# Query products in token halves between the heads of a sliding-window attention

**Trace summary.** One profiled execution on the slowest core, in us unless ns is written; L12 is line 12 of the kernel. 1 busy time (PEld: TensorE's weight loads), 2 busy tenths in 40 slices (PEclk: granted clock), 3 DMA queues, 4 the chain that ended last, 5 costly groups with the idle time before them and its releaser, 6 DMA issues.

```text
span 1982.0 us, 35201 instructions
## 1 busy us (share of the span) xinstructions
PE 1932.7 (98%) x14489; PEld 1910.9 (96%) x14489; DVE 1400.6 (71%) x2048; ACT 961.0 (48%) x1507; POOL 133.6 (7%) x167
## 2 busy tenths in 40 slices
PE   6999999999999999999999999999978999999998
PEld 6999999999999999999999999999957999999997
DVE  7768568578878677477786784785475785774864
ACT  7535335337756345255563452453265663552542
POOL 0000000002200000000010000000010000000000
PEclk9999999999999999999999999999999999999998
DMA  5546345322235355354333553553200353543531
GB/s 171 159 121 183 97 141 157 107 75 83 78 110 149 100 161 161 107 157 145 107 115 103 176 144 102 161 159 109 77 22 1 96 165 112 160 139 113 163 119 59
DMA packets 80207, 241.12 MB, mean 122 GB/s; under 512 B 9104, under 2 KB 15536, under 8 KB 80032
## 3 DMA queue, kind: packets, MB, share of 16 engines
q1 hardware_dynamic: 65152, 188.31, 26.7%
q0 software_dynamic: 13312, 48.66, 12.8%
q10 hardware_dynamic: 1584, 1.90, 0.3%
HBM read 190.52 MB, written 3.69 MB: 98 GB/s over the span
## 4 chain that ended last, share of the span: by engine, by line
PE 92%; DVE 4%; ACT 3%; issue 1%; ACTq 0%; DVEq 0%
PE ps L604 49%; PE ps L577 39%; ACT gw_f L1367 1%; PE ps L962 1%; PE ps L879 1%; PE ps L826 0%; DVE w_lo L1465 0%; DVE gw_f L1800 0%; PE ps L863 0%; PE ps L703 0%; ACT w_hi L1016 0%; ACT xs_hi L1180 0%; DVE gw L1465 0%; DVE xs_lo L1465 0%; PE ps L711 0%
## 5 line engine op out<-in xcount | busy, mean ns | idle before, releaser
L604 PE MATMUL ps<-xs_hi,gw 128*128 128x288 f32 x4928 | 994.1, 296 | 17.2 <-DVE gw L1465 15.8
L604 PEld LDWEIGHTS ps<-xs_hi,gw 128*128 128x128 f32 x4928 | 794.5, 188 | 19.4 <-DVE gw L1465 17.1
L604 PE MATMUL ps<-xs_lo,gw 128*128 128x288 f32 x2464 | 727.8, 295 | 0.0
L1465 DVE TENSOR_TENSOR gw<-raw,gw 128x1024 fp32r<-128x1024 f32 (+1 forms) x352 | 382.1, 1090 | 121.7 <-ACT gw L1027 64.9
L604 PEld LDWEIGHTS ps<-xs_lo,gw 128*128 128x128 f32 x2464 | 463.4, 188 | 0.3
L577 PE MATMUL ps<-act_hi,w_hi 128*128 128x288 f32 x1648 | 352.6, 296 | 0.7 <-DVE w_lo L1465 0.7
L577 PE MATMUL ps<-act_lo,w_hi 128*128 128x288 f32 x1648 | 352.6, 296 | 0.0
L577 PE MATMUL ps<-act_hi,w_lo 128*128 128x288 f32 x1648 | 352.5, 295 | 0.0
L1016 ACT ACTIVATE w_hi<-raw 128x1024 fp32r<-128x1024 f32 (+1 forms) x140 | 141.2, 1009 | 379.9 <-PE ps L577 376.3
L577 PEld LDWEIGHTS ps<-act_hi,w_hi 128*128 128x128 f32 x1648 | 265.3, 189 | 0.9 <-issue 0.9
L577 PEld LDWEIGHTS ps<-act_lo,w_hi 128*128 128x128 f32 x1648 | 265.4, 189 | 0.0
(11 more groups left out here) (211 smaller groups left out, 2036.6 us busy)
## 6 DMA issues: line engine op xcount, KB each, us to landing
raw<-w_gu SPq DMA_DIRECT2D x176, 512.0 KB, 4.2
raw<-raw POOLq DMA_DIRECT2D x87, 512.0 KB, 4.5
raw<-w_gu SPq DMA_DIRECT2D x87, 256.0 KB, 4.5
raw<-w_dn SPq DMA_DIRECT2D x32, 512.0 KB, 3.6
raw<-w_dn SPq DMA_DIRECT2D x32, 384.0 KB, 3.2
raw<-w_dn SPq DMA_DIRECT2D x32, 320.0 KB, 2.9
raw<-w_rec SPq DMA_DIRECT2D x20, 512.0 KB, 3.2
raw<-w_dn SPq DMA_DIRECT2D x32, 192.0 KB, 3.0
```

Of the source, the lines that this page charges most:

```text
L604: ins = nc.tensor.matmul(ps[:, bank, 0:HT], gv(wt, w)[:, 0, p * P:(p + 1) * P], xb(xt, p, b)[:, 0, :], start=start and i == n == 0, stop=s ...
L1465: nc.vector.tensor_tensor(out, a, b, ALU.subtract).then_inc(made, 1)
```

**Old kernel.**

- median of 3 runs: 1983.71 us
- the profiled execution: 1984.09 us
- its span in the trace: 1982.0 us
- TensorE matmul busy: 1932.7 us (98%)
- VectorE busy: 1400.6 us (71%)
- ScalarE busy: 961.0 us (48%)
- chain that ended last: PE 92%, DVE 4%, ACT 3%, issue 1%
- mean granted TensorE clock: 0.994

**Reference program.**

```python
q = hn @ p['attn_w_q'][j]                       # (576, 1024) x (1024, 1024), 16 heads of 64
# prompt: blocks of WINDOW = 128 queries against their own and the preceding block of keys
s = jnp.einsum('bnqkgd,bnskd->bnkgqs', qg, k) * (HEAD_DIM ** -0.5)
s = jnp.where(valid, s + bias, NEG)             # bias: ALiBi, by head
m = jnp.maximum(jnp.max(s, axis=-1, keepdims=True), sink)
p = jnp.exp(s - m)
p = p / (jnp.sum(p, axis=-1, keepdims=True) + jnp.exp(sink - m))
o = jnp.einsum('bnkgqs,bnskd->bnqkgd', p, v)
y = o @ p['attn_w_o'][j]
```

**Modification.** Only the first two query jobs remain whole. The other six are made in two token halves each (256 prompt tokens; 256 prompt tokens and the 64 sample tokens), 24 matmuls a half. The first half stands ahead of the loop over the heads, each of the others in one pass of the loop, between the scores of head h + 2 and the values and turn of head h. All halves go to bank 3, so that each waits for VectorE to have taken the half before it. The attention outputs all go to bank 2, so `values(m)` waits for `rest_o(m - 1)`. VectorE's `rest_o` moves ahead of `maximum(h + 1, 0)` and `normalise(h)`; the weight splits of later jobs (`prep_next`) stand at the ends of even passes of the loop on ScalarE and VectorE.

```diff
--- before.py
+++ after.py
@@ -344,6 +344,8 @@
         prob_turned = sem("prob_turned")
         pt_ready = sem("pt_ready")
         pv_done = sem("pv_done")
+        q_half_done = sem("q_half_done")
+        q_half_evac = sem("q_half_evac")
         o_hi_made = sem("o_hi_made")
         att_ready = sem("att_ready")
         y_out = sem("y_out")
@@ -831,7 +833,7 @@
                     if h == 0:
                         pe.wait_ge(std_made, 5)
                         pe.wait_ge(k_dup_made, 1)
-                    pe.wait_ge(dve_evac, evac(base["q"] + (0 if h == 0 else KD - 2)))
+                    pe.wait_ge(dve_evac, evac(base["q"]))
                     for b in range(NBLK):
                         ins = block_scores(h, b)
                     ins.then_inc(scores_done, 1)
@@ -868,41 +870,58 @@
 
                     pe.wait_ge(pt_ready, 2 * m + 2)
                     if m == 0:
-                        pe.wait_ge(dve_evac, evac(base["q"] + KD - 1))
-                    if m >= 2:
-                        pe.wait_ge(att_ready, m - 1)
+                        pe.wait_ge(dve_evac, evac(base["q"] + 1))
+                    else:
+                        pe.wait_ge(att_ready, m)
                     g = m // 4
                     for b in range(NBLK):
                         for t in ([0] if b == 0 else [2 * b - 1, 2 * b]):
                             kb = b if t == 2 * b else b - 1
                             for a in range(2):
-                                ins = nc.tensor.matmul(ps[64 * a:64 * a + 64, 2 + m % 2, b * P:(b + 1) * P],
+                                ins = nc.tensor.matmul(ps[64 * a:64 * a + 64, 2, b * P:(b + 1) * P],
                                                        v_tok[:, kb, 64 * g:64 * g + 64],
                                                        pt[a][:, t * P:(t + 1) * P],
                                                        start=t in (0, 2 * b - 1), stop=t == 2 * b)
                     ins.then_inc(pv_done, 1)
 
                 j0 = base["q"]
-                for m in range(KD):
+
+                def q_half(i):
+
+                    j, c = j0 + 2 + i // 2, i % 2
+                    o, width = BLOCKS[c]
+                    if c == 0:
+                        pe.wait_ge(lo_made, j + 1)
+                        pe.wait_ge(dve_evac, evac(j - 1))
+                    else:
+                        pe.wait_ge(q_half_evac, i // 2 + 1)
+                    for k in range(KD):
+                        hi, lo = xs_tile(k)
+                        for n, (a, b) in enumerate(((w_hi, hi), (w_hi, lo), (w_lo, hi))):
+                            ins = nc.tensor.matmul(ps[:, 3, 0:width], wv(a, j % 2, k), halves(b, o, width),
+                                                   start=k == n == 0, stop=k == KD - 1 and n == 2)
+                    ins.then_inc(q_half_done if c == 0 else job_done, 1)
+
+                for m in range(2):
                     slot_free(pe, j0 + m)
                     job(j0 + m, (j0 + m) % 2, KD, xs_tile, cut=BLOCKS,
                         ready=(lambda k: (xs_ready, 2 * KD + k + 1)) if m == 0 else None,
                         order=NORD if m == 0 else range(KD),
-                        inside={0: (5, lambda: stats(4)), KD - 1: (1, lambda: scores(1))}.get(m))
-                    if m == 4:
-                        scores(0)
-                    if m == 6:
-                        pe.wait_ge(v_tok_made, 1)
-                        turn(0)
+                        inside=(5, (lambda: stats(4), lambda: scores(0))[m]))
+                scores(1)
+                pe.wait_ge(v_tok_made, 1)
+                q_half(0)
                 scores_first(2)
                 for h in range(N_HEADS + 1):
                     if h + 2 < N_HEADS:
                         scores_step(h + 2)
                     if h == N_HEADS:
                         sample_scores(0)
+                    if h + 1 < 2 * (KD - 2):
+                        q_half(h + 1)
                     if h >= 2 and h % 2 == 0:
                         values(h // 2 - 1)
-                    if 0 < h < N_HEADS:
+                    if h < N_HEADS:
                         turn(h)
 
 
@@ -1321,11 +1340,10 @@
                 round_y(KD - 1)
             def attention():
                 act.wait_ge(misc_loaded, 32)
-                for m in range(KD - 1):
-                    prep_next(base["q"] + m)
-                    if m == 4:
-                        exponentials(0, 0)
-                        exponentials(0, 1)
+                prep_next(base["q"])
+                exponentials(0, 0)
+                exponentials(0, 1)
+                prep_next(base["q"] + 1)
                 exponentials(1, 0)
                 for h in range(1, N_HEADS + 1):
                     if h < N_HEADS:
@@ -1338,10 +1356,10 @@
                         act.wait_ge(pv_done, q // 2)
                     nc.scalar.activation(pt[q % 2][:, 0:512], ps[:, 6, :], ACT.Copy)
                     nc.scalar.activation(pt[q % 2][:, 512:7 * P], ps[:, 7, 0:3 * P], ACT.Copy).then_inc(pt_ready, 1)
-                    if h == 1:
-                        prep_next(base["q"] + KD - 1)
                     if h >= 3 and h % 2 == 1:
                         round_o((h - 3) // 2)
+                    if h % 2 == 0 and h <= 2 * (KD - 2):
+                        prep_next(base["q"] + 1 + h // 2)
                 round_o(KD - 1)
                 sample_exponentials(0)
                 sample_exponentials(1)
@@ -1384,7 +1402,7 @@
                                      ACT.Copy).then_inc(sample_pt, 1)
             def round_o(m):
                 act.wait_ge(pv_done, m + 1)
-                nc.scalar.activation(act_hi[:, m * NT:m * NT + SEQ], ps[:, 2 + m % 2, :], ACT.Copy).then_inc(o_hi_made, 1)
+                nc.scalar.activation(act_hi[:, m * NT:m * NT + SEQ], ps[:, 2, :], ACT.Copy).then_inc(o_hi_made, 1)
             act.dma_start(params[:, :, :], A["params"]).then_inc(params_loaded, 16)
             for m in range(N_PAIR, KD):
                 act.dma_start(x[:, m, :], A["xT"][m]).then_inc(x_loaded[m], 16)
@@ -1924,43 +1942,64 @@
                 dve.wait_ge(att_loaded, 16 * 5)
                 dve.wait_ge(misc_loaded, 32)
                 own(nc.vector.tensor_scalar(neg_sinks, sinks[:, 0:N_HEADS], -1.0, None, ALU.mult))
-                for m in range(KD):
-                    j = j0 + m
+
+                def q_new(m, acc):
                     g = m // 4
-                    dve.wait_ge(job_done, j + 1)
-                    nc.vector.scalar_tensor_tensor(q_p[:, m, :].rearrange("p (a n) -> p a n", a=2), ps2(j % 2, 256), neg_scale,
-                                                   rstd[:, 0:SEQ].rearrange("p (a n) -> p a n", a=2),
-                                                   ALU.mult, ALU.mult)
                     for p in range(2):
                         t = (2 * (m % 4) + p) * DEC_SEQ
                         ins = nc.vector.scalar_tensor_tensor(
                             q_s[64 * g:64 * g + 64, :, t:t + DEC_SEQ],
-                            by_seq(ps[64 * p:64 * p + 64, 2 * (j % 2) + 1, 256:256 + NS]), scale,
+                            by_seq(acc[64 * p:64 * p + 64]), scale,
                             by_seq(rstd[64 * g:64 * g + 64, SEQ:NT]), ALU.mult, ALU.mult)
                     ins.then_inc(dve_evac, 1)
-                    if m < KD - 1:
-                        prep_next(j)
-                    if m == 4:
-                        maximum(0, 0)
-                        maximum(0, 1)
-                    if m == 5:
-                        normalise(0)
-                    if m == 6:
-                        maximum(1, 0)
-                        maximum(1, 1)
+
+                def q_evac(m):
+                    j = j0 + m
+                    dve.wait_ge(job_done, j + 1)
+                    nc.vector.scalar_tensor_tensor(q_p[:, m, :].rearrange("p (a n) -> p a n", a=2), ps2(j % 2, 256),
+                                                   neg_scale, rstd[:, 0:SEQ].rearrange("p (a n) -> p a n", a=2),
+                                                   ALU.mult, ALU.mult)
+                    q_new(m, ps[:, 2 * (j % 2) + 1, 256:256 + NS])
+
+                def q_half_out(i):
+                    m, c = 2 + i // 2, i % 2
+                    if c == 0:
+                        dve.wait_ge(q_half_done, i // 2 + 1)
+                    else:
+                        dve.wait_ge(job_done, j0 + m + 1)
+                    t = slice(256 * c, 256 * c + 256)
+                    ins = nc.vector.scalar_tensor_tensor(q_p[:, m, t], ps[:, 3, 0:256], neg_scale, rstd[:, t],
+                                                         ALU.mult, ALU.mult)
+                    if c == 0:
+                        ins.then_inc(q_half_evac, 1)
+                    else:
+                        q_new(m, ps[:, 3, 256:256 + NS])
+
+                q_evac(0)
+                prep_next(j0)
+                maximum(0, 0)
```

(19 more changed lines are left out.)

**Predicted.** A chain of turns between engines, with no engine full, was taken to bound the head loop. Four pairs (34 to 40 us), one even pass (4 to 5) and the start (about 2) lose 40 to 47 us: 2026 us, range 2006 to 2046.

**Effect.** New time over old: 1.0311, so slower.

The changed kernel takes 2044.47 us, median of 4 runs (2043.61 to 2050.44), against 1983.63 us: ratio 1.0311, 95% interval 1.0296 to 1.0326, so 3.1% slower, some 61 us. The profiled execution has a span of 2042.5 us against 1982.0.

A forecast was written before the change was run, and what follows sets the result against it.

The forecast's parts named there:

- the moved matmuls cost nothing by themselves: Head loop on TensorE: six products move into the loop and their matmul time stays the same.
- The chain of an even pass: Even pass of the head loop, from the preceding transposes through the evacuation of a query half: 6.5 us.
- The chain of an odd pass: Odd pass of the head loop, from exponentials to a three-part evacuation, ahead of the scores too: 5.1 us.
- The sum of idle time: TensorE: four pairs 34 to 40 us, one more even pass 4 to 5, start about 2: 40 to 47 us lost.
- the raise: Two heads of the loop: 8.5 us more TensorE idle time taken as nearer 10, for accumulator reads and handovers.
- A lower clock through the idle time would add: TensorE: a lower clock through the idle time would add to the loss; no size given.
- The direction: Whole kernel: slower, chance 0.91, against 0.03 for within 0.2% and 0.06 for faster.
- The strongest way to the other side: Head loop: evacuations never hold the halves, which fill eleven heads' waits, 12 us, giving 1972 us; faster had chance 0.06.
- One bank for the halves: Head loop: each half needs VectorE to have taken the half before, which stands late in VectorE's program; no separate size.

**Why the prediction was right.**

The forecast was slower, about 2026 us within 2006 to 2046; the time was 2044.47 us, 1.5 us below the upper end. The main cause of the outcome is the order of VectorE's program: the evacuations of the query halves stand behind two pieces of work that wait for ScalarE after TensorE's transposes, the weight rest (VectorE's part of a later job's weight split) and the output rest (its part of an attention output). TensorE waits for the evacuations, and ScalarE for TensorE. With these two put behind the evacuations and all else of the change kept, the kernel took 1981.99 us, ratio 0.9997 to the kernel before.

- That the moved matmuls cost nothing by themselves was right. With the two pieces moved, TensorE was busy 1932.7 us, as before the change.
- The chain of an even pass (exponentials, copies, rounding the weights, their rest, two maxima, evacuation) was forecast at 6.5 us from the transposes. In the trace it runs from 1474.31 to 1480.24 us, 5.9 us, in that order. With the weight rest alone put behind the evacuation, TensorE's 19.4 us of waits in even passes were gone and the kernel took 2012.55 us.
- The chain of an odd pass (exponentials, copies, rounding the output, its rest, one maximum, evacuation) was forecast at 5.1 us, also ahead of the scores. In the trace it takes 4.5 us (1489.32 to 1493.80), and the 23.5 us of wait stand ahead of the scores. With the output rest alone put behind the evacuation these waits were gone and the kernel took 2011.12 us.
- The sum of idle time was too high: 40 to 47 us were forecast, 34.3 us more idle time were measured. Neighbouring operations of one engine overlap at their ends in the trace, so the sum of their means exceeds the time that they take together: two maxima, taken as 1.8 us, took 1.5 us. The forecast also raised 8.5 us for two heads to nearly 10 for accumulator reads and handovers. In the pair of passes read here TensorE stood 4.72, 1.06 and 3.89 us, 9.7 in all and 7.5 more than the 2.2 of before, so the raise had no ground.
- The mis-sized term is the clock. "A lower clock through the idle time would add" stood in the text with no price in the sum, and it was worth 26.2 us, the rise of TensorE's busy time for the same matmuls. In waits of 3.9 and 4.7 us the granted clock fell to 0.50, which is 1.2 GHz, while the short waits of before, 2.2 us at the longest, had left it at 0.96 on average over 30 us of the loop. With matmuls put into the 3.9 us waits, a half behind one ran at 1.00 and took 3.8 us instead of 6.3, and the whole kernel 2033.69 us. The Trainium skill, "TensorE: Matmul & The Clock Gate", section "What's actually happening", says that the slow state is the default and that activity releases it; this trace agrees, with 0.50 behind each long wait and 1.00 late in the half that follows.
- That the time lay inside the range is in part luck. The idle time was set some 9 us too high and the clock 26 us too low, and the difference is the 18 us between 2026 and 2044.47. With the forecast idle time and the clock as measured it would have been about 2052 us, above the range. The direction and the chains do not hang on this.
- The strongest way to the other side, engines far enough ahead that evacuations never hold the halves, with 1972 us, joined two conditions that the runs part. With the holding evacuations taken away the time was 1981.99 us, no gain that can be measured; 12.9 us of waits for the exponentials stayed, as each half stood behind the scores. With the halves put ahead of the scores as well, and their evacuations first in VectorE's pass, that wait fell to 2.3 us and the time to 1976.35 us, ratio 0.9965 (0.9951 to 0.9979), so the way exists but gave 7.1 us and not 12.
- One bank for the halves does not by itself hold TensorE: it was kept in every run, and the waits for evacuations vanished when the two pieces were moved. With the halves ahead of the scores as well, 4.3 us of them came back.

In the trace an idle engine leaves a ready evacuation lying: VectorE stood 8.9 us while the half, finished at 1473.45 us, was evacuated only at 1479.82, as VectorE's next instruction was the weight rest. The Trainium skill, "PSUM — Partial Sum Buffer", section "Engine vs sequencer instructions", says that VectorE's queue is strictly first in, first out; the trace agrees.

**What to carry to other kernels.**

When work is moved into a loop to fill idle time, follow each new semaphore into the program of the engine that raises it: what stands ahead of it there, and what that waits for, becomes a wait of the engine that was to be filled, even if the engine in between is idle. The moved work has to stand ahead of the instruction that waits: here it covered nothing until it did. Price idle time of TensorE twice, once as the wait and once as the work behind it at 1.2 GHz, wherever the waits are long enough that the trace shows the clock falling.

**What the runs showed that was not expected.**

- The slow clock cost three quarters as much as the waits: 26.2 us beside 34.3 us. A half of 320 columns behind a wait took 6.3 us against 3.8 us at full clock, with a mean granted clock of 0.55.
- Adding 120 matmuls, 17.1 us of TensorE's work (five times 3.42 us), made the kernel 10.8 us faster than the change without them: they ran in TensorE's idle time (83.6 us without them, 69.0 with them), and the halves behind them ran at full clock. The halves behind the next wait, which was not filled, also shortened, from between 4.5 and 4.8 us to between 3.8 and 4.2: behind that wait of 4.7 us the clock came back earlier than in the changed kernel. Why it did was not tested.
- Short waits did not always spare the clock: in the kernel before, too, it stood at 0.50 in two stretches of some 3 us, from about 1453.2 and 1504.4 us, though no wait there was over 2.2 us.
